# Hybrid recurrent and delta-rule layer on eight cores: two queue positions moved at the seam between the head groups

**Profile.** One profiled execution on the slowest core, in us unless ns is written; L12 is line 12 of the kernel. 1 busy time (PEld: TensorE's weight loads), 2 busy tenths in 40 slices (PEclk: granted clock), 3 DMA queues, 4 the chain that ended last, 5 costly groups with the idle time before them and its releaser, 6 DMA issues.

```text
span 603.4 us, 8680 instructions; the slowest of 8 cores (594.6 to 603.4 us)
## 1 busy us (share of the span) xinstructions
PE 537.3 (89%) x3266; PEld 414.3 (69%) x3266; DVE 397.5 (66%) x685; ACT 326.1 (54%) x532; POOL 266.2 (44%) x221
## 2 busy tenths in 40 slices
PE   2669999989999979998999998999989989898994
PEld 1235777778788768775777666777777777676763
DVE  1897478748878999677999959534535435444432
ACT  3633456545664571676777746353453544546652
POOL 0765343242435267898888844430101101103562
PEclk9779999989999999999999989799999999999998
DMA  8502336415452503403121010103112121302530
GB/s 207 195 0 71 105 108 181 136 50 183 158 182 73 193 36 65 134 31 117 40 73 53 1 43 21 31 34 87 45 42 61 35 78 51 106 1 70 175 105 35
DMA packets 38601, 51.49 MB, mean 85 GB/s; under 512 B 25568, under 2 KB 27040, under 8 KB 38560
## 3 DMA queue, kind: packets, MB, share of 16 engines
q1 hardware_dynamic: 38560, 50.94, 27.8%
HBM read 47.22 MB, written 3.70 MB: 84 GB/s over the span
## 4 chain that ended last, share of the span: by engine, by line
PE 51%; DVE 16%; POOL 10%; ACT 8%; DMA 7%; issue 6%; SPq 1%; DVEq 0%; ACTq 0%; POOLq 0%
PE pp L1562 15%; PE pp L1584 9%; POOL w_lo L625 6%; PE pair L1600 4%; PE pp L1710 3%; PE pair L1664 3%; DMA w_raw<-in_w_q 3%; DVE work L1110 3%; ACT w_hi L731 3%; PE pair L1791 3%; DVE work L1174 2%; PE pair L1931 2%; PE pair L1913 2%; DMA work<-in_w_q 2%; DMA keys<-in_wab 2%
## 5 line engine op out<-in xcount | busy, mean ns | idle before, releaser
L625 POOL TENSOR_TENSOR w_lo<-w_raw,w_hi 128x1024 fp32r<-128x1024 f32 x28 | 68.0, 2428 | 177.7 <-ACT w_hi L731 177.7
L1562 PE MATMUL pp<-hT_hi,w_hi 128*128 128x512 f32 x256 | 105.8, 413 | 7.8 <-DVE hT_lo L1118 3.7
L1562 PE MATMUL pp<-hT_hi,w_lo 128*128 128x512 f32 x256 | 101.0, 394 | 0.0
L1562 PE MATMUL pp<-hT_lo,w_hi 128*128 128x512 f32 x256 | 100.6, 393 | 0.0
L1562 PEld LDWEIGHTS pp<-hT_hi,w_hi 128*128 128x128 f32 x256 | 48.4, 189 | 28.0 <-issue 7.9
L1331 DVE SCALAR_TENSOR_TENSOR work<-work,eglast,pair 128x128 f32<-128x128 f32 x48 | 15.9, 343 | 76.4 <-PE pair L1938 76.4
L1584 PE MATMUL pp<-hT_hi,w_hi 128*128 128x512 f32 x128 | 55.6, 434 | 3.3 <-DVE work L1174 2.1
L1562 PEld LDWEIGHTS pp<-hT_lo,w_hi 128*128 128x128 f32 x256 | 48.5, 190 | 10.8 <-issue 1.7
L1562 PEld LDWEIGHTS pp<-hT_hi,w_lo 128*128 128x128 f32 x256 | 48.5, 190 | 10.3
L1584 PE MATMUL pp<-hT_hi,w_lo 128*128 128x512 f32 x128 | 54.6, 426 | 0.0
L731 ACT ACTIVATE w_hi<-w_raw 128x1024 fp32r<-128x1024 f32 x36 | 37.9, 1053 | 28.8 <-PE pp L1562 14.4
(11 more groups left out here) (255 smaller groups left out, 1295.2 us busy)
## 6 DMA issues: line engine op xcount, KB each, us to landing
grams<-in_xT SPq DMA_DIRECT2D x8, 512.0 KB, 12.4
w_raw<-in_w_k SPq DMA_DIRECT2D x8, 512.0 KB, 4.7
w_raw<-in_w_z SPq DMA_DIRECT2D x8, 512.0 KB, 4.1
work<-in_w_z SPq DMA_DIRECT2D x8, 512.0 KB, 3.9
work<-gc_rows SPq DMA_DIRECT2D x8, 512.0 KB, 5.1
w_raw<-in_w_x SPq DMA_DIRECT2D x8, 512.0 KB, 4.2
w_raw<-in_w_v SPq DMA_DIRECT2D x8, 512.0 KB, 3.7
w_raw<-in_w_o SPq DMA_DIRECT2D x8, 512.0 KB, 3.6
```

The costliest lines, as they stand in the source:

```text
L625: nc.gpsimd.tensor_tensor(w_lo[buf][:], w_raw[RAWS[unit][0]][:], w_hi[buf][:].bitcast(F32), ALU.subtract).then_inc(lo_split[buf], 1)
L1562: mm = nc.tensor.matmul(dst[:, cols], w[buf][:, d * P:(d + 1) * P], h[:, d, cols], start=(r == 0), stop=(r == PASSES * KT - 1))
```

**Old kernel.**

| what | value |
|---|---|
| median of three runs | 601.28 us |
| the profiled execution's own time | 605.05 us |
| its span on the slowest core | 603.4 us |
| spans of the eight cores | 594.6 to 603.4 us |
| mean granted TensorE clock per core | 0.969 to 0.975 |
| busy: TensorE | 537.3 us, 89% |
| busy: VectorE | 397.5 us, 66% |
| busy: ScalarE | 326.1 us, 54% |
| busy: GpSimd | 266.2 us, 44% |
| chain that ended last: TensorE, VectorE, GpSimd, ScalarE, DMA | 51%, 16%, 10%, 8%, 7% |

**Reference program.**

```python
h = rmsnorm(x, norm_w)
proj = einsum('bsd,de->bse', h, w_in)
# recurrent heads
xc = causal_dwconv(lru_x, lru_conv_w) + lru_conv_b
r, i = sigmoid(xc @ wa + ba), sigmoid(xc @ wx + bx)
log_a = -8.0 * r * softplus(-lam)
a = exp(log_a)
b = sqrt(-expm1(2 * log_a)) * (i * xc)
hl = associative_scan(h[t] = a[t] * h[t-1] + b[t])
# delta-rule heads
q, k, v = split(silu(causal_dwconv(dn_qkv, dn_conv_w)))
o = gated_delta_rule(l2norm(q), l2norm(k), v, g, beta)
out = rmsnorm(x + concat(gated_norm(hl), gated_norm(o)) @ w_out)
```

**Patch.** On ScalarE the first tap of the second half of value head 0 moves ahead of the two decay activations of the last recurrent head. On VectorE the edge taps and the second-half taps of value head 0 move ahead of the decay product of the last recurrent head, and that head's scan (with the product before it) moves behind the normalising of head 6 and the two scaled copies of the turned values of head 0.

```diff
@@ ScalarE
                 level64(0)
                 lru_gates(NH - 1, None)
+                value_tap(0, 1)
                 lru_decay(NH - 1)
-                value_tap(0, 1)
                 key_turned(0, 0)
                 key_turned(0, 1)
                 lru_sqrt(NH - 1)
@@ VectorE
                 level64(0)
                 lru_opened(NH - 1)
-                lru_mult(NH - 1)
                 value_edge_taps(0)
                 for i in range(1, TAPS):
                     value_taps(0, 1, i)
-                lru_scan(NH - 1)
+                lru_mult(NH - 1)
                 lru_out(NH - 2)
                 value_turned(0, 0)
                 value_turned(0, 1)
+                lru_scan(NH - 1)
                 value_edge(1)
                 for i in range(1, TAPS):
                     value_taps(1, 0, i)
```

**Effect.** Change in run time: +0.77%.

The changed kernel takes 607.84 us (median of 11 runs) against 603.39 us for the kernel before in the same comparison (11 runs; the 601.28 us above were its first three). The ratio is 1.0077, with a 95% interval of 1.0056 to 1.0098: 3.4 to 5.9 us more, and above the predicted range. Ratios leave out executions in which the cores of one die ran at a lower granted clock, here one of the changed kernel (617.95 us).

What follows compares the result with a forecast made beforehand. TensorE was taken to set the pace, stopping for VectorE. Product from 374.2 (1.2 us), GpSimd operation 0.5, scan 2.3, edge copy and taps 2.4 gave 380.6 against 378.5: 2.1 us later, so 603.3 us, range 600.6 to 605.3.

Steps and rivals of the forecast that it cites:

- The stop that goes: TensorE's 2.11 us wait at 369.34, head 1's second half waiting for head 0's second-half taps, would vanish, but not as gain.
- the stop ahead of head 2: TensorE's 1.18 us wait at 378.61 for head 1's first-half taps would stay and decide when TensorE goes on.
- the two estimates ahead of the sum: Before head 2's stop: head 0's taps end about 4.6 us earlier; ScalarE's order puts head 0's SiLU about 0.3 us later.
- The hold of the scan's product: On VectorE, the product ahead of the last recurrent head's scan, ready at 372.2, would wait for GpSimd's split until 374.2.
- The step to the stop: Head 1's first-half taps, which release TensorE for head 2, would end at 380.6 against 378.5, 2.1 us later.
- The other side: VectorE's product and scan get in ahead of GpSimd's split: taps end at 378.1, 0.4 us earlier, for 600.9 us.

**Why the prediction was wrong.**

**The main cause of the slowdown is that the new order makes VectorE wait, while the holds by GpSimd that it had before stay as long as they were.** Take the stretch from the last gated-input product on GpSimd to the end of head 1's first-half taps on VectorE, behind which TensorE goes on with head 2. It grew from 17.1 to 20.7 us on all eight cores. VectorE's idle time in it grew from 0.6 to 4.0 us: before, the product and the scan of the last recurrent head ran while ScalarE's SiLU and TensorE's turn of head 0's values were under way; now VectorE waits for the square root, the SiLU and the turn, and the product and the scan stand behind them. With the scan moved alone the idle time was 4.2 us, with head 0's taps moved alone 1.4 us. Held time did not grow, 3.8 us before and 3.6 us after; it moved. Before, the gated-input product held the decay product (3.13 us instead of 1.22) and GpSimd's weight split held a 128x128 scaling (2.18 us instead of 0.29). Now the first edge tap of head 0, one element wide, waits out the gated-input product (2257 ns instead of 214), and the product ahead of the last scan waits out the split (2.33 us instead of 1.22).

**The holds still decide whether the new order is slower than the old one.** With the edge taps put behind the large taps and the split put behind the scan, the changed order took 16.8 us for the stretch and 1.0020 of the time before (0.9987 to 1.0053), against 1.0077 with the change; the idle time stayed at 3.8 us. The old order without its holds was not run, so it is open whether it would be faster still.

**The stop that goes: as forecast, without a gain.** It was said that TensorE's 2.11 us stop for head 0's second-half taps would go, and that it would not be the gain because the stop ahead of head 2 decides. The first stop went; one of 2.38 us for the SiLU took its place, and the stop ahead of head 2 grew from 1.18 to 3.51 us.

**The step that failed: the two estimates ahead of the sum.** It was said that the taps of head 0 would end 4.6 us earlier and that the SiLU would come about 0.3 us later. Counted from the start of the gated-input product, the large taps ended at 5.3 instead of 7.8 us, 2.5 us earlier, and the SiLU started 2.07 us later. The prediction used the exclusion of VectorE and GpSimd for the scan's product, but did not hold it against the edge taps: 4.6 us come out only if they still take their 0.73 us. In fact the hold that had lain on the decay product (1.9 us) went over to the first edge tap (2.0 us). And the SiLU was put later by ScalarE's order alone; but the square root ahead of it waits for the decay product, which now stands behind the held taps, so it started at 7.71 instead of 5.64 us. That this comes from the hold on the edge taps is shown: with the edge taps behind the large ones the square root started at 5.78 us. The second scaled copy of head 0's values, put at 372.2, ended at 373.98, which is 375.0 on the clock of the profile before, and the split, put at 372.0, started at 373.8 on that clock.

**The hold of the scan's product: right in kind, smaller in size.** It was to wait until the split ended, from 372.2 to 374.2; it was held 1.1 us, since it came 1.1 us after the start of the split and not 0.2 us. Product, scan and taps then took 7.2 us from 373.89 to 381.10, where 8.4 us had been said. The late SiLU accounts for the miss at this stop: it put the split's end 2.0 us later than forecast, and what followed took 0.4 us less.

**The sum and the range.** The step to the stop was put at +2.1 us and measured +3.6 us. That it would reach the end held: the rest of the core is 225.0 us before and 225.6 us after. The range ended at 605.3 us and had no case in which the taps themselves are held. It was set against 601.28 us, and the kernel before took 603.39 us in the comparison, so 2.1 us of the 4.5 us between forecast and measured time are the base; but the measured step of 4.45 us is also just beyond the 4.0 us that the range allowed over its own base. The other side, 0.4 us of gain if VectorE were not held, is about what the kernel with both holds gone showed in the stretch, 0.3 us.

**Whether the two halves of the change add up is not settled.** Moving only the taps cost 1.0040, moving only the scan 1.0096, both 1.0077. With only the scan moved, most of the 2.1 to 3.5 us in the stretch is no hold: the turn still came late there, and the product and scan (4.2 us) simply stood behind it. The changed order matched the time before only where the taps come early as well and neither is held.

**The time does not follow the stretch alone.** With only the edge hold removed the stretch fell by 1.9 us and the time stayed at 1.0082; behind its single 5.0 us stop TensorE's granted clock stood at 0.57 over 10 us, and the rest of every core took 227.7 to 228.2 us, against a mean of 225.6. The clock lost 1.2 to 1.5 us more behind that stop than on six of the changed kernel's cores, and another 1.7 us some 160 us later, which only one core of the changed kernel shows. That the clock is the whole of these 2.4 us was not tried by itself.

**What to carry to other kernels.**

An operation that fills a wait costs little where it stands; before it is moved behind the wait, count the wait and the operation both. Look also at what GpSimd runs at the new place: with two inputs in SBUF even one element per partition can wait for a whole 2.4 us operation, and all that stands behind it waits too. Removing a stop of TensorE gains only if the next stop does not move back; read the path to that next stop on every engine, through the activation that the moved operation feeds. When time is won on such a path, see whether the idle time that is left gathers into one long stop: here 1.9 us won in the stretch came with 2.4 us lost behind a stop of 5.0 us.

**What the runs showed of the hardware.**

- The engines take turns. In the changed kernel the short GpSimd operation issued at 375.11 waited out VectorE's product (1.57 us instead of 0.59), the scan behind that product took 2.56 instead of 2.29 us, and the next GpSimd operation waited out the scan (2.49 us instead of 0.63).
- A VectorE tap that reads PSUM and SBUF is not held: with the edge taps behind, three of 511 to 509 elements took 2.31 us right beside the gated-input product.
- A table load of ScalarE's next function runs ahead of that function's wait: with the change the load for the square root took 364.89 to 366.17 us, and the square root itself waited until 368.14.
- A hold lasts as long as the other engine's operation still runs, whatever the size of the held one: the same gated-input product held a product of 1024 elements in each partition for 1.9 us and a tap of one element for 2.0 us.
- TensorE's clock falls to half (granted 0.50, the 1.2 GHz level) after the stops at the seam also in the kernel before, which loses 1.7 to 6.8 us of full-speed time within 40 us, core by core, and 3.4 us on five of the eight. The Trainium skill, page "TensorE: Matmul & The Clock Gate", section "What's actually happening", says that "the default state is throttled, and activity releases the throttle"; the traces agree, with 1.00 granted again in the fourth 10 us from the gated-input product on in the kernels shown.
